# Output gates of a two-layer backbone: seven half-size products a block in both layers, and beside the attention

**Profile.** One profiled execution on the slowest core, in us unless ns is written; L12 is line 12 of the kernel. 1 busy time (PEld: TensorE's weight loads), 2 busy tenths in 40 slices (PEclk: granted clock), 3 DMA queues, 4 the chain that ended last, 5 costly groups with the idle time before them and its releaser, 6 DMA issues.

```text
span 1858.6 us, 22237 instructions
## 1 busy us (share of the span) xinstructions
PE 1624.3 (87%) x9303; PEld 904.8 (49%) x9303; DVE 613.5 (33%) x1142; ACT 335.3 (18%) x830; POOL 167.0 (9%) x211
## 2 busy tenths in 40 slices
PE   6999999999999999889888899999998666665666
PEld 2656445677785433324222477778875323232222
DVE  3755335587744112122120424345222111110101
ACT  4123334211132100100001422442020000000001
POOL 5002200344211000000000001100000000000000
PEclk9999999999999999999999999999998877787778
DMA  9525005254686999999999533236887999999996
GB/s 368 195 68 167 1 1 182 91 200 161 238 317 248 351 423 421 420 422 421 421 422 421 222 105 77 77 129 236 292 317 321 421 421 420 421 421 420 421 420 273
DMA packets 132047, 528.37 MB, mean 284 GB/s; under 512 B 9966, under 2 KB 74644, under 8 KB 76396
## 3 DMA queue, kind: packets, MB, share of 16 engines
q1 hardware_dynamic: 129260, 523.64, 71.5%
q0 software_dynamic: 2688, 3.32, 1.0%
HBM read 525.84 MB, written 1.07 MB: 284 GB/s over the span
## 4 chain that ended last, share of the span: by engine, by line
PE 61%; DMA 33%; DVE 3%; ACT 1%; issue 1%; SPq 0%; DVEq 0%; ACTq 0%
DMA ring<-in_w_e_dram 31%; PE ps L913 14%; PE ps L1490 9%; PE ps L1248 6%; PE ps L1325 4%; PE ps L1233 4%; PE ps L1516 4%; PE ps L1292 3%; PE ps L1188 3%; PE ps L825 2%; PE ps L1423 2%; PE ps L1056 2%; PE ps L1150 2%; PE ps L1451 1%; PE ps L1172 1%; DMA ring<-in_w_in_dram 1%
## 5 line engine op out<-in xcount | busy, mean ns | idle before, releaser
L1490 PE MATMUL ps<-ring,arena 128*32 128x256 f32 (+1 forms) x2832 | 372.6, 502 | 107.3 <-DMA ring<-in_w_e_dram 104.1
L1490 PEld LDWEIGHTS ps<-ring,arena 128*32 128x32 f32 (+1 forms) x2832 | 121.4, 128 | 338.1 <-DMA ring<-in_w_e_dram 167.9
L1516 PE MATMUL ps<-ring,arena 128*32 128x256 f32 (+1 forms) x1496 | 209.1, 540 | 72.2 <-DMA ring<-in_w_e_dram 70.6
L1516 PEld LDWEIGHTS ps<-ring,arena 128*32 128x32 f32 (+1 forms) x1496 | 67.2, 136 | 209.5 <-issue 104.4
L913 PE MATMUL ps<-arena,ring 128*128 128x512 f32 (+1 forms) x464 | 169.0, 520 | 0.0
L2447 DVE COPY arena<-ps 32x512 f32<-32x512 f32 (+1 forms) x124 | 68.6, 553 | 282.3 <-PE ps L1516 281.0
L1889 ACT ACTIVATE arena<-ps 128x512 f32<-128x512 f32 (+1 forms) x32 | 15.7, 492 | 730.0 <-PE ps L1490 730.0
L2440 DVE TENSOR_TENSOR arena<-arena,ps 128x512 f32<-128x512 f32 (+1 forms) x32 | 17.8, 555 | 370.9 <-PE ps L1490 370.9
L1571 ACT ACTIVATE arena<-ps 128x256 f32<-128x256 f32 (+7 forms) x176 | 84.4, 486 | 250.2 <-PE ps L1248 115.0
L1978 DVE SCALAR_TENSOR_TENSOR arena<-ring,cT,arena 128x2048 f32<-128x2048 f32 x49 | 123.1, 2548 | 10.9 <-DMA ring<-in_w_mod_dram 10.1
L913 PEld LDWEIGHTS ps<-arena,ring 128*128 128x128 f32 x464 | 86.8, 190 | 74.8 <-issue 71.0
(11 more groups left out here) (256 smaller groups left out, 1682.2 us busy)
## 6 DMA issues: line engine op xcount, KB each, us to landing
ring<-in_w_e_dram SPq DMA_DIRECT2D x362, 1024.0 KB, 15.4
ring<-in_w_in_dram SPq DMA_DIRECT2D x44, 1024.0 KB, 9.8
ring<-in_w_mod_dram SPq DMA_DIRECT2D x40, 1024.0 KB, 8.9
arena<-in_w_e_dram SPq DMA_DIRECT2D x17, 1024.0 KB, 7.4
ring<-in_w_out_dram SPq DMA_DIRECT2D x8, 1024.0 KB, 11.1
arena<-in_w_mod_dram SPq DMA_DIRECT2D x8, 1024.0 KB, 13.3
arena<-in_w_br_ml_dram SPq DMA_DIRECT2D x8, 512.0 KB, 7.1
ring<-maxima SPq DMA_DIRECT2D x2, 1024.0 KB, 7.3
```

What stands on the lines that cost most here:

```text
L1490: mm = pe.matmul(ps[M * j:M * j + M, m, 0:NW], XSTs[l][e // GROUP % 2][:, kk, e % GROUP, 0:M], w[:, k, j * NW:(j + 1) * NW], start=kk == 0 ...
L1516: mm = pe.matmul(ps[M * j:M * j + M, 3, 0:NW], lhs, w[:, k, j * NW:(j + 1) * NW], start=kk == 0, stop=kk == KD - 1)
```

**Timings so far.**

| what | before |
|---|---|
| time, median of 3 | 1860.77 us (1860.59 to 1864.66) |
| the profiled execution's own time | 1860.35 us |
| its span | 1858.6 us, 22237 instructions |
| busy: PE, PEld, DVE | 1624.3, 904.8, 613.5 us |
| busy: ACT, POOL | 335.3, 167.0 us |
| chain that ended last | PE 61%, DMA 33%, DVE 3%, ACT 1%, issue 1% |

**Task.**

```python
def merge(a, b, m, gates, w_br_mla, w_br_na, w_br_ml, w_out):
    g_a, g_b, g_m = jnp.split(jax.nn.sigmoid(gates), 3, axis=-1)
    flat = lambda t: t.reshape(t.shape[:2] + (-1,))
    y = g_a * (flat(a) @ w_br_mla) + g_b * (flat(b) @ w_br_na) + g_m * (m @ w_br_ml)
    return y @ w_out
...
    (cq, ckv, kr, nq, nk, nv, mq, mk, mv, mo, mg, bg) = split_in(h @ w_in)   # bg: the gates
    y = merge(a, b, mlstm_output(m, mo, g_ml), bg, w_br_mla, w_br_na, w_br_ml, w_out)
```

**Change tried.** All 24 blocks of both layers (12 in each) are made by the seven-product scheme. In layer 0 a half is 256 tokens, in layer 1 it is 128. A block uses two PSUM banks, A and B, in place of three: the products P1, P6, P7, P4 run through A, and P2, P5, P3 through B, in the order P1, P2, P6, P5, P7, P3, P4. Blocks beside the attention use banks 6 and 7, the others alternate between banks 0, 1 and 2, 5. ScalarE copies P1, P6, P5 and P4 away, VectorE adds P2, P7 and P3. GpSimd makes token sums and weight sums in layer 1 too, and for the blocks beside the attention in both. In layer 1 the branch products have two banks in place of three.

```diff
-PRODUCTS = ("P1", "P2", "P5", "P6", "P3", "P4", "P7")
+PRODUCTS = ("P1", "P2", "P6", "P5", "P7", "P3", "P4")
+EARLY, BLOCKS = 3, 12
+L_TOKENS = (T, SEQ)
...
 def product_banks(n):
 
-    return n % 2, 2, 5
+    if n < EARLY:
+        return ((6, 7), (7, 6))[n % 2]
+    return ((0, 1), (2, 5))[n % 2]
+
+def early_products(l, i):
+
+    nu = len(Layer(l).units)
+    if l:
+        return 4 * max(2, 7 * EARLY * i // nu)
+    return max(8, 28 * EARLY * i // nu)
...
-def branch_bank(l, u):
+def branch_bank(u):
 
-    return 3 + (u % 3 if l else u % 2)
+    return 3 + u % 2
...
+            def gate_sums_made(l):
+
+                token_sums(l)
+                for n in range(1, BLOCKS):
+                    if n == EARLY:
+                        pool.wait_ge(sem("attn_v"), before("attn_v", l) + len(layers[l].units) // 2)
+                    weight_sums(l, n)
+                    if l == 0 and n == 9:
+                        mod_rows(3)
...
+                def gate_matmul(n, p, k, w):
+
+                    A11, A12, A21, A22 = token_quarters(l)
+                    S1, S2, S3, S4 = token_sums_of(l)
+                    B11, T3, B21, B22 = quarters(w)
+                    T1, T2, T4 = weight_sums_of(l, n)
+                    A, B = (ps[:, b, 0:L_TOKENS[l] // 2] for b in product_banks(n))
+                    name = PRODUCTS[p]
+                    o, wt, at = dict(P1=(A, B11, A11), P2=(B, B21, A12), P6=(A, T2, S2), P5=(B, T1, S1), P7=(A, T3, S3),
+                                     P3=(B, B22, S4), P4=(A, T4, A22))[name]
...
+                        elif name == "P6":
+                            pe.wait_ge(sem("token_sums"), tokens + 2)
+                            pe.wait_ge(sem("weight_sums"), sums + 2)
+                            pe.wait_ge(sem("part_copied"), copied + 1)
+                        elif name == "P5":
+                            pe.wait_ge(sem("gate_added"), added + 1)
...
+                    mm = pe.matmul(o, wt[:, k, :], at[:, k, :], start=name in ("P1", "P2", "P5") and k == 0, stop=k == 3,
+                                   skip_group_check=True)
...
                 def seven_products(n, u, w, wb):
 
-                    assert taken[0] - 1 == gate_block(n)
-                    B11, T3, B21, B22 = quarters(w)
-                    A, B, C = (ps[:, b, 0:256] for b in product_banks(n))
...
+                    assert taken[0] - 1 == gate_block(l, n)
+                    for p in range(7):
                         for k in range(4):
-                            mm = pe.matmul(o, wt[:, k, :], at[:, k, :], start=start and k == 0, stop=k == 3, skip_group_check=True)
...
+                            gate_matmul(n, p, k, w)
+                        if PRODUCTS[p] == "P5":
+                            branch_product(u, wb)
                     branch_product(u + 1, wb)
...
-                        if jp and l == 0:
-                            seven_products(u // 2 - 3, u, wg, wb)
-                            continue
...
-                            branch_product(u + half, wb)
+                            seven_products(u // 2, u, next_slot(), wb)
+                        else:
+                            branch_product(u, wb)
+                            branch_product(u + 1, wb)
...
                 for u in range(0, 24, 2):
-                    if l or u < 6:
+                    if u < 6:
                         for v in (u, u + 1):
                             gated(v)
                             mods(v)
                         continue
-                    n = (u - 6) // 2
-                    gate_sums_early(n, u)
+                    n, g = u // 2, (sg_m[u % 4], sg_m[(u + 1) % 4])
+                    gate_add(n, "P2", *g)
                     mods(u)
-                    gate_sums(n, u)
+                    gate_add(n, "P7", *g)
+                    gate_add(n, "P3", *g)
                     gated(u)
                     gated(u + 1)
                     mods(u + 1)
```

More of the change, by code:

```diff
@@ L153 @@
       "nq0", "nq1", "nk0", "nk1", *(f"nv{t}" for t in range(4)), "ckv", "kr_parts", "cq0", "cq1", "kr", "ckv_sum", "cq_sum",
-      "mo0", "mo1", *(f"q{h}" for h in range(HEADS)), "k0", "k1", *(f"v{t}" for t in range(4)), "mo2", "mo3",
-      *(f"gate{f}" for f in range(6))]
+      "mo0", "mo1", *(f"q{h}" for h in range(HEADS)), "k0", "k1", *(f"v{t}" for t in range(4)), "mo2", "mo3"]
 PROJECTION_BANK, BANK_USED_BY = [], []
@@ L224, with gate_block, ended @@
 _assign_slots()
-PRODUCTS = ("P1", "P2", "P5", "P6", "P3", "P4", "P7")
-def gate_block(n):
-    return BASE[0] + ring_loads(0).index(("in", 0, C_BG + n % 3 * D + (n // 3 + 1) * BLK, BLK))
-def product_banks(n):
-    return n % 2, 2, 5
-def branch_bank(l, u):
-    return 3 + (u % 3 if l else u % 2)
+PRODUCTS = ("P1", "P2", "P6", "P5", "P7", "P3", "P4")
+EARLY, BLOCKS = 3, 12
+L_TOKENS = (T, SEQ)
+def gate_block(l, n):
+    return BASE[l] + ring_loads(l).index(("in", l, C_BG + n % 3 * D + n // 3 * BLK, BLK))
+def product_banks(n):
+    if n < EARLY:
[6 more added lines that the diff above has]
+    return max(8, 28 * EARLY * i // nu)
+def ended(l, i):
+    first = early_products(l, i) if i else 0
+    return [divmod(p, 7) for p in range(7 * EARLY) if first <= 4 * p + 3 < early_products(l, i + 1)]
+def branch_bank(u):
+    return 3 + u % 2
 def max_load(layer, u):
@@ L409, in backbone, with token_quarters, token_sums_of, weight_sums_of @@
         wsh = wuq_flat[:, 512:768].rearrange("p (s k e) -> p s k e", s=2, k=KD)
[L411 to L416, removed]
+        def token_quarters(l):
+            n = L_TOKENS[l] // 2
+            return [hT[:, 4 * kh:4 * kh + 4, T - L_TOKENS[l] + n * th:T - L_TOKENS[l] + n * th + n] for th in range(2) for kh in range(2)]
+        def token_sums_of(l):
+            if l:
+                return [hT[:, 4 * kh:4 * kh + 4, P * th:P * th + P] for th in range(2) for kh in range(2)]
+            A21 = token_quarters(0)[2]
+            return [v.rearrange("p (k t) -> p k t", k=4) for v in (held[:, 0:1024], held[:, 1024:2048], wuq_flat)] + [A21]
+        def weight_sums_of(l, n):
+            if l:
+                return [mT[:, :, 0:P], mT[:, :, P:2 * P], view(6144, 4, T)[:, :, 0:P]]
+            places = mixer_consts[:, 1152:1664], view(9728 if n < EARLY else 23040, 512), rows[:, 4, :]
+            return [v.rearrange("p (k n) -> p k n", k=4) for v in places]
+        sg_m = [view(14352 + 512 * b, T) for b in range(4)]
         def quarters(w):
@@ L726, in subtract, with token_sums @@
                 return pool.tensor_tensor(o, a, b, ALU.subtract)
[L728 removed]
+            def token_sums(l):
+                A11, A12, A21, A22 = token_quarters(l)
+                S1, S2, S3, S4 = token_sums_of(l)
+                done_ = before("token_sums", l)
                 pool.wait_ge(sem("n1_lat"), KD)
                 pool.wait_ge(sem("n1_ctx"), KD)
[L732 to L738, removed]
@@ new lines, in token_sums @@
+                subtract(S3, A11, A21).then_inc(sem("token_sums"), 1)
+                pool.wait_ge(sem("token_sums"), done_ + 3)
+                if l == 0:
+                    pool.wait_ge(sem("proj_ready"), pj_index(l, "v3") + 1)
+                    pool.wait_ge(sem("roped"), 1)
+                weight_sums(l, 0, (0, 1))
+                if l == 0:
+                    pool.wait_ge(sem("proj_ready"), pj_index(l, "mo3") + 1)
+                subtract(S4, A12, S2).then_inc(sem("token_sums"), 1)
@@ L743, in weight_sums @@
+                weight_sums(l, 0, (2, 3))
+            def weight_sums(l, n, which=range(4)):
+                load = gate_block(l, n)
                 B11, B12, B21, B22 = quarters(w_slot(load))
+                T1, T2, T4 = weight_sums_of(l, n)
+                made, used_ = before("weight_sums", l) + 4 * n, before("products", l) + 7 * (n - 1) + 1
                 pool.wait_ge(landed(load), 16 * USE[load])
-                if n:
-                    pool.wait_ge(sem("products"), 7 * (n - 1) + 1 + PRODUCTS.index("P5"))
@@ L756, in weight_sums @@
[L756 to L763, removed]
+                for i in which:
+                    if n and i != 2:
+                        pool.wait_ge(sem("products"), used_ + PRODUCTS.index(("P5", "P6", None, "P4")[i]))
+                    if i:
+                        pool.wait_ge(sem("weight_sums"), made + i)
+                    o, a, b = ((T1, B12, B11), (T2, B22, T1), (B12, B22, B12), (T4, B21, T2))[i]
+                    subtract(o, a, b).then_inc(sem("weight_sums"), 1)
@@ L1174, in values @@
                     mm.then_inc(sem("attn_v"), 1)
-                def gate_products(n0, n1):
[L1178 to L1192, removed]
+                def gate_matmul(n, p, k, w):
+                    A11, A12, A21, A22 = token_quarters(l)
+                    S1, S2, S3, S4 = token_sums_of(l)
+                    B11, T3, B21, B22 = quarters(w)
+                    T1, T2, T4 = weight_sums_of(l, n)
```

(110 more changed lines are left out.)

108 lines of the change are left out of this document (25 added, 83 removed).

**Forecast.** TensorE was taken as the bound beside the attention and in the merge of the output gates. Attention -4 us (layer 0) and -1 (layer 1), both merges 0, sum to -5 us: 1856 us, range 1846 to 1867 us.

**Outcome.** Change in run time: +0.66%.

The changed kernel takes 1874.62 us (median of 4, 1873.83 to 1876.89) where the kernel before takes 1860.9 us (median of 4): a ratio of 1.0066, 95% interval 1.0053 to 1.008, so it is 0.7% slower. Its profiled execution has a span of 1872.2 us (1858.6 before).

What follows compares the result with a forecast made beforehand.

Steps and rivals of the forecast that it cites:

- 0 (merge, layer 0): Merge of layer 0: no change in time, 0 us, as its blocks already have seven products.
- The sum that the prediction made for layer 1: Layer 1 merge: VectorE about 5.2 us behind the last block's end at P2's sum; TensorE wants it after 3.5 us.
- Layer 1, waits: Merge of layer 1: P5 waits for VectorE's sum of P2 in four blocks, 6 to 7 us, cancelling the merge's gain.
- Layer 1, cheaper products: Layer 1: a block costs 6.2 us instead of 6.9, giving 6 us over the merge's nine blocks.
- Attention of layer 0: Three blocks beside it: cheaper products give back 5 us, copies and sums may cost 1 us; -4 us.
- Attention of layer 1: Blocks beside it: 2 us from cheaper products, one expected to be taken back by the softmax chain; -1 us.
- The stages behind begin earlier by as much: Stages behind the gates, expert loads included, begin earlier by the summed 5 us.
- The way to slower that was named: Copies and sums pace every block: 1 us in twelve blocks beyond the waits, about 1868 us; slower by over 0.3%: 0.22.

**Why the prediction was wrong.**

The forecast was 1856 us, 5 us faster, within 1846 to 1867 us; the kernel takes 1874.62 us, 13.7 us slower than before. The main cause is the merge of layer 0, which grew from 168.8 to 182.2 us because each block of gates has two PSUM banks in place of three: the product P5 now overwrites the bank of P2 and must wait until VectorE has added P2, and VectorE gets to that sum only after a modulation sum for both streams. With the third bank given back alone the merge took 170.9 us and the kernel 1863.22 us, ratio 1.0003 (0.9993 to 1.0012) to the kernel before; with the modulation sums nearly left out and two banks kept, the merge took 170.4 us, while the kernel before did not react to that at all (168.8 us).

**The wait of P5 was seen, but for layer 1 only. This is the step that failed: "0 (merge, layer 0)".** The prediction reasoned that layer 0 changes only beside the attention, since its merge already had seven products a block, and so priced the two banks in layer 1 alone. The number of products did not change there, but the banks and the order of P5 and P6 did. The sum that the prediction made for layer 1 (when VectorE is through with P2, against when TensorE wants the bank) would have shown it with the durations of layer 0: behind the end of a block come a copy (0.39 us) and a sigmoid (0.63), four gating operations of 0.69 on 512 columns (2.8), a modulation sum of 2 x 2.31 = 4.6 for two streams, and the sum of P2 with its handover (0.4): 9.0 us with the gaps between them. TensorE wants it after a branch product (1.7) and three products (5.2), 6.9 us. That is 2.1 us of wait, and the trace has 2.12. Blocks behind a branch product of 3.4 us wait 1.4 us, those with two gating operations in place of four 0.5 us, and seven blocks wait 9.5 us in sum by the waits view. Taking the modulation sums away gave 11.8 us back; 1.7 us of these are TensorE's clock, which fell to half behind one of the waits, and the prediction had no term for that. The prediction had the row of 2.35 us for one modulation sum from layer 1, where there is one stream; layer 0 has two.

**Layer 1, waits: the right mechanism, and a size that is partly luck.** The prediction had P5 wait for the sum of P2 in four blocks, 6 to 7 us in all, in the merge of layer 1. Taking the modulation sums away shortened this merge by 7.1 us, from 96.1 to 89.0. But the waits view has only 5.7 us for these sums, in five waits, of which 1.1 us stay. Another 1.7 us are the clock, which the prediction did not have: behind the longest wait, of 2.2 us, the granted clock was 0.50 from about 1306.5 to 1309.5 us, and 24 records of TensorE took 5.56 us instead of 3.84. That the branch products of layer 1 have two banks in place of three was not tried alone; no wait of TensorE for a gating operation shows in this merge.

**Layer 1, cheaper products: too much was counted.** The pace was right: 32 records of 128 columns take 3.57 us, 0.112 each, where 0.111 was taken from products of 129 columns. But the merge with hardly any modulation sums gains 3.9 us (92.9 to 89.0) instead of 6: TensorE's busy time falls by 5.1 us (91.7 to 86.6), and 1.1 us of it are lost to new waits for VectorE's sums of products. Why the busy time falls by 5.1 us and not by 6 was not tried. Net, the merge of layer 1 lost 2.9 us where no change was forecast.

**Attention of layer 0: near.** Forecast were 4 us less, from cheaper products less 1 us for copies and sums; measured are 3.3, from 92.2 to 88.9. Both traces have a granted clock of 0.96 on average from 245 to 290 us. In the kernel before with hardly any modulation sums it stayed at 1.00 there and the stage took 90.5 us, so two traces of which only one has this fall differ by 1.7 us from that alone.

**Attention of layer 1: a gain of 1 us forecast, a loss of 0.5 measured.** Its products are cheaper, but TensorE has more idle time there: 55.2 busy of 59.2 us against 56.7 of 58.7 for the same stretch of the kernel before. In the second half of this attention the chain of waits runs through VectorE's bias sums and maxima where it ran through TensorE before. That this chain sets the pace there is argued from the traces and was not tried.

**"The stages behind begin earlier by as much": true in the other direction.** Apart from the merge of layer 1, the stages between the merge of layer 0 and the end took what they took before, within 1 us each, but for 2.3 us of a slower clock at the start of layer 1 and 3.1 us less from the end of its merge on. Of these 3.1 us, 1.5 lie in the first 48 us, where the granted clock was 0.93 in the kernel before and 1.00 in the changed one; the rest lies in the DMA-bound part and its cause stays open.

**The way to slower that was named, 1868 us by copies and sums in every block, is not what happened.** With the modulation sums away the same copies and sums let the merges run at 170.4 and 89.0 us.

**What to carry to other kernels.**

When a change takes a buffer away, list who waits for each one that is left, and read off what stands in front of that release in the queue of the engine that gives it, in every stage that uses the code and not only in the one whose arithmetic changes. A sum of 0.42 us that held nobody up cost up to 2.1 us a block once the next product needed its bank, since a side task of 4.6 us stood in front of it. A wait can also cost more than its own length: behind some of them TensorE's clock fell to half for about 3 us. Moving the side task to another place between two such sums only moves the wait, and two of them in one place made it worse (3.4 us). What worked here was to keep the buffer (170.9 us for the merge of layer 0) or to leave half of the side task out (170.7 us); a place in the queue behind which no release follows soon was not found. The Trainium skill, page "PSUM — Partial Sum Buffer", section "Engine vs sequencer instructions", states that the queues of ScalarE, VectorE and GpSimd are strictly first in, first out; the trace agrees: P2 was ready at 374.98 us and its sum began at 378.51, when the modulation sum in front of it had ended.

**What the runs showed of the hardware.**

VectorE and GpSimd can slow each other when both work on SBUF. A modulation sum (128x2048, two SBUF inputs) takes 2.35 us alone and up to 3.39 us beside GpSimd's subtractions, and a subtraction of 128x512 takes 1.27 us alone and up to 3.45 us when it meets a modulation sum. In the kernel whose second modulation sum stands behind the sum of P2, four such operations took 11.15 us instead of the 9.2 that four times 2.31 would be. The Trainium skill, page "SBUF — State Buffer", section "SBUF: two separate sides", states that the port pair that both share is locked by whichever starts first, for its whole instruction, and the other blocks; for VectorE this holds in a 2-port mode or with two SBUF inputs against a GpSimd instruction that reads SBUF. The durations agree: the longest subtraction is 3.45 - 1.27 = 2.2 us over its time alone, about one modulation sum.

TensorE's clock can fall behind a wait in the middle of dense work, and the fall can cost nearly as much as the wait. In the merge of layer 0 the changed kernel has two waits of 2.12 us. Behind the first the granted clock stayed at 1.00 and the next eight records took 1.99 us; behind the second it was 0.50 for about 3.3 us and they took 3.67 us. Behind all four waits of 3.4 us, in the kernel whose second modulation sum stands behind the sum of P2, it was 0.50 for about 3 us.

The granted clock can also fall at the start of layer 1, after 4 us in which TensorE was busy for 2.05 us. From 1072.9 to 1076.9 us the changed kernel had 0.68 of the full clock on average, then 0.50, which is the lower level of 1.2 GHz, and the stage took 11.9 us instead of 9.6 (windows view, the granted clock is the third number from the end):

```profile
1068.90:1072.90 4.00, 2.05 (x16) 1.86 (x16) 4.00 (x14) 3.94 (x12) 1.95 (x10) 1.00 0.01 4
1072.90:1076.90 4.00, 2.60 (x16) 2.30 (x16) 2.64 (x9) 1.63 (x5) 0.00 (x0) 0.68 0.00 0
1076.90:1080.80 3.90, 3.63 (x17) 0.66 (x17) 0.00 (x0) 0.21 (x1) 0.00 (x0) 0.50 0.00 0
```

With hardly any modulation sums both the changed kernel and the kernel before had the same fall (12.1 us for this stage each), and the kernel with the third bank had none (9.6 us), with the same work in that stretch. So the fall does not come from the banks. What decides whether it happens was not found, and because of it 2.3 us of the difference between two single traces should not be put down to a change.
